# Moving the state-space tables behind a norm, the extra expert place to another unit, and three gate groups into the second attention's loop

### Which function is being tuned?

```python
def first_block(x, mem, ...):
    h = rms_norm(x, mix_norm_g[l])
    ...                                   # convolution and dilated attention
    x = x + mixed @ w_out[l]
    h = rms_norm(x, xattn_norm_g[l])
    m = rms_norm(mem, mem_norm_g[l])
    x = x + memory_cross_attention(h, m, w_xq[l], w_xk[l], w_xv[l], w_xo[l])
    h = rms_norm(x, moe_norm_g[l])
    x = x + hierarchical_moe(h, ...)      # 32 experts, inner width 512
    ...

def second_block(x, ...):
    h = _rmsnorm(x, norm_mix_g[l])
    z = h @ w_in[l]
    q, k, v, f, u_ssm, g_attn, g_ssm = jnp.split(z, splits, axis=-1)
    ...
    y_attn = _forgetting_attention(q, k, v, f + b_forget[l]).reshape(b, s, D_ATTN)
    y_ssm = _s5(u_ssm, ssm_A_re[l], ssm_A_im[l], ssm_log_dt[l], ...)
    mixed = (jax.nn.sigmoid(g_attn) * (y_attn @ w_proj_attn[l])
             + jax.nn.sigmoid(g_ssm) * (y_ssm @ w_proj_ssm[l]))
    x = x + mixed @ w_out[l]
    x = x + _hier_moe(_rmsnorm(x, norm_ffn_g[l]), ...)   # 32 experts, inner width 256
    ...
```

### Which lines change?

1. The tables' DVE instructions move from the scalars into a function of their own behind the norm, at the head of the cross attention's DVE program. The tables lie in another tile, so the query copies no longer wait for their store; the sine comes behind the sixth of those copies; POOL stores the tables behind H and G; ACT waits for the stores before it ends the stage.
2. The extra expert place holds the second unit (first experts) or the third (second experts), one in either stage, where the second experts had two. Waits and load order follow.
3. Three gate groups are made inside the second attention's loop, one product a step, in bank 7, and copied out by ACT; the products with V use bank 6 alone. The fourth group comes near the end of the loop.

```diff
@@ mem_act
-            act.wait_ge(S("sp_tab"), 1)
-            nc.scalar.activation(tab_cs, tab_cs, ACT.Sin).then_inc(S("tab_sin"), 1)
...
-        tab_cs = work[:, 0:2 * SS * CH].rearrange("p (a s n) -> p a s n", a=2, n=CH)
+        tab_cs = spare[:, 1024:1024 + 2 * SS * CH].rearrange("p (a s n) -> p a s n", a=2, n=CH)
@@ s5_scalars_dve (28 lines of the tables go to s5_tables_dve, unchanged but for the scratch tile)
-            L(dve.tensor_scalar(v(7), v(2), float(STEPS), None, ALU.mult))
...
-            dve.sem_inc(S("tab_sin"), 1)
@@ s5_matrices_pool
                 if u == T - 1:
                     resnorm_pool("n5", T - 1, T)
-                    pool.wait_ge(S("tab_sin"), 2)
-                    pool.dma_start(Km[:, 0:2 * SS * CH], work[:, 0:2 * SS * CH]).then_inc(S("tab_out"), 16)
-                    pool.dma_start(Km[:, 2 * SS * CH:3 * SS * CH], junk2[:, :]).then_inc(S("tab_out"), 16)
...
+            pool.wait_ge(S("tab_sin"), 2)
+            pool.dma_start(Km[:, 0:2 * SS * CH], spare[:, 1024:1024 + 2 * SS * CH]).then_inc(S("tab_out"), 16)
+            pool.dma_start(Km[:, 2 * SS * CH:3 * SS * CH], junk2[:, :]).then_inc(S("tab_out"), 16)
             pool.wait_ge(S("g_late"), 4)
-            pool.wait_ge(S("tab_out"), 32)
@@ s5_late_dve
-            dve.wait_ge(S("tab_out"), 32)
@@ xattn_act
-            act.wait_ge(S("tab_out"), 32)
             for f in range(KD):
                 act.wait_ge(S("q5_sum"), since("q5_sum") + f + 1)
                 nc.scalar.mul(qx(f), ps[:, f, :], -XSCALE)
+                if f == 5:
+                    act.wait_ge(S("sp_tab"), 1)
+                    nc.scalar.activation(tab_cs, tab_cs, ACT.Sin).then_inc(S("tab_sin"), 1)
+            act.wait_ge(S("tab_out"), 32)
             end_stage("act", act)
@@ xattn_dve
+            s5_tables_dve(dve)
             s5_late_dve(dve)
@@ experts
+        def turn_of(ff, at):
+            return at if at < extra_unit(ff) else at - 1
+        def unit_in_front(ff, at):
+            turn = turn_of(ff, at) - n_places(ff)
+            return turn if turn < extra_unit(ff) else turn + 1
...
-            for at in range(n_places(ff) + n_extra(ff), len(UNITS)):
-                unit_eaten(sp, m, at - n_places(ff))
+            for at in range(n_places(ff) + 1, len(UNITS)):
+                unit_eaten(sp, m, unit_in_front(ff, at))
                 load(at)
@@ fox_pe
-                if i in (N2 + 1, N2 + 4):
-                    mix_first(pe, (i - N2) // 4)
+                if 8 <= i < 8 + 9 * GATES_IN_LOOP and (i - 8) % 9 < KD:
+                    gate_product(pe, *divmod(i - 8, 9))
+                if i == N2 + 4:
+                    mix_first(pe, 3)
...
-                    if hp >= 2:
-                        pe.wait_ge(S("f2_out"), since("f2_out") + hp - 1)
+                    if hp:
+                        pe.wait_ge(S("f2_out"), since("f2_out") + hp)
...
-            for i in (2, 3):
-                mix_first(pe, i)
@@ fox_act
+                if i >= 15 and (i - 15) % 9 == 0 and (i - 15) // 9 < GATES_IN_LOOP:
+                    g = (i - 15) // 9
+                    act.wait_ge(S("mx_sum"), since("mx_sum") + g + 1)
+                    nc.scalar.copy(sg[:, g, :], ps[:, 7, :]).then_inc(S("fox_out"), 1)
...
+        def gate_product(pe, g, k):
+            if k == 0:
+                if g == 0:
+                    arrived(pe, "ga0")
+                pe.wait_ge(S("fox_out"), since("fox_out") + 12 + g)
+            last = nc.tensor.matmul(ps[:, 7, :], weight("ga0")[:, k, g * P:g * P + P], hT[:, k, :], start=k == 0,
+                                    stop=k == KD - 1)
+            if k == KD - 1:
+                last.then_inc(S("mx_sum"), 1)
```

More of the change, by code:

```diff
@@ L46 @@
 PLACES2 = 18
-EXTRA1 = 1
-EXTRA2 = 2
+EXTRA_UNIT1 = 1
+EXTRA_UNIT2 = 2
 IN_HALVES = (6, 7)
@@ L131, in shared_semaphores @@
                                   ("fox", 12), ("mx", 32), ("r8", 8))),
-                         ("out", (("g1", 24), ("m4", 22), ("fox", 12)))):
+                         ("out", (("g1", 24), ("m4", 22), ("fox", 15)))):
         base = 0
@@ L154, in shared_semaphores @@
     for i in range(PLACES1):
-        shared[f"w9_{i}"] = (f"w6_{i}", 16 * len(range(i + EXTRA1, 3 * NE, PLACES1)) + 16 * (i in IN_HALVES))
+        shared[f"w9_{i}"] = (f"w6_{i}", 16 * len(range(i, 3 * NE - 1, PLACES1)) + 16 * (i in IN_HALVES))
     shared["w9_x0"] = ("w6_x0", 16)
@@ L173, in recycled_semaphores @@
              "x_zero", "ysT_out", "glu_done", "fox_qn", "fox_placed_act", "fox_placed_dve", "f2_norm", "f2_bias", "f2_norm_pool",
-             "gelu", "gelu_in", "gelu_tanh", "w9_x1") + tuple(f"w9_{i}" for i in range(PLACES1, PLACES2))
+             "gelu", "gelu_in", "gelu_tanh") + tuple(f"w9_{i}" for i in range(PLACES1, PLACES2))
     earlier = ("raw_ready", "rot_c_ready", "swap_used", "rotated", "conv_tap", "conv_turned", "conv_done",
@@ L177, in recycled_semaphores @@
                "halves_set", "a1_norm_act", "id_in", "mem_in", "sp_ra", "sp_sin", "x5_max", "x5_norm",
-               "g_ready", "gt_turned", "gt_out", "ks_ready", "sp_done", "tab_sin", "g_late")
+               "g_ready", "gt_turned", "gt_out", "ks_ready", "sp_done", "tab_sin")
     assert len(later) == len(earlier)
@@ L1191, in s5_matrices_pool, with s5_tables_dve, L @@
                 pool.dma_start(Tm[s // 2, :, :, s % 2, 32 * s:256], KS[:, :, 0:256 - 32 * s]).then_inc(S("t_out"), 16)
+        def s5_tables_dve(dve):
+            def L(i):
+                link("dve", dve, i)
+            v = lambda i: sc[:, i, :]
+            L(dve.tensor_scalar(v(7), v(2), float(STEPS), None, ALU.mult))
+            L(dve.tensor_scalar(v(4), v(7), 1.0 / TWO_PI, ROUND, ALU.mult, ALU.add))
+            L(dve.tensor_scalar(v(4), v(4), -ROUND, None, ALU.add))
+            for c in split_two_pi():
+                L(dve.scalar_tensor_tensor(v(7), v(4), -c, v(7), ALU.mult, ALU.add))
+            L(dve.tensor_scalar(v(8), v(7), 3072.0, None, ALU.add))
+            L(dve.tensor_scalar(v(8), v(8), -3072.0, None, ALU.add))
+            L(dve.tensor_tensor(v(16), v(7), v(8), ALU.subtract))
+            full = [P, SS, CH]
+            chunk = row("iota_chunk").unsqueeze(1).to_broadcast(full)
+            fl = lambda w: w.rearrange("p a b -> p (a b)")
+            tc, ts = tab_cs[:, 0], tab_cs[:, 1]
+            turn = junk[:, :].rearrange("p (s n) -> p s n", n=CH)
+            L(dve.tensor_tensor(ts, v(8).unsqueeze(2).to_broadcast(full), chunk, ALU.mult))
+            L(dve.tensor_scalar(fl(turn), fl(ts), 1.0 / TWO_PI, ROUND, ALU.mult, ALU.add))
+            L(dve.tensor_scalar(fl(turn), fl(turn), -ROUND, None, ALU.add))
+            for c in split_two_pi():
+                L(dve.scalar_tensor_tensor(fl(ts), fl(turn), -c, fl(ts), ALU.mult, ALU.add))
+            L(dve.tensor_tensor(turn, v(16).unsqueeze(2).to_broadcast(full), chunk, ALU.mult))
+            L(dve.tensor_tensor(ts, ts, turn, ALU.add))
+            L(dve.tensor_scalar(fl(turn), fl(ts), math.pi / 2, -TWO_PI, ALU.is_gt, ALU.mult))
+            L(dve.scalar_tensor_tensor(fl(tc), fl(ts), math.pi / 2, fl(turn), ALU.add, ALU.add))
+            L(dve.tensor_scalar(fl(tc), fl(tc), -math.pi, math.pi, ALU.max, ALU.min))
+            L(dve.tensor_scalar(fl(ts), fl(ts), -math.pi, math.pi, ALU.max, ALU.min))
+            dve.sem_inc(S("sp_tab"), 1)
+            dve.wait_ge(S("sp_exp"), 3)
+            L(dve.tensor_copy(tab_r, v(15).unsqueeze(2).to_broadcast(full)))
+            L(dve.memset(tab_r[:, :, 0:1], 0.0))
+            dve.sem_inc(S("tab_sin"), 1)
         def s5_late_dve(dve):
@@ L1817, in build @@
         yb = work[:, 6 * D:8 * D].rearrange("p (a n) -> p a n", a=4)
-        gb = work[:, 8 * D:8 * D + 512].rearrange("p (a n) -> p a n", a=2)
+        gb = work[:, 9 * D:9 * D + 512].rearrange("p (a n) -> p a n", a=2)
         hb = work[:, 8 * D + 512:9 * D].rearrange("p (a n) -> p a n", a=2)
-        hTb = work[:, 9 * D:9 * D + 512].rearrange("p (a c s) -> p a c s", a=2, c=2)
+        hTb = work[:, 8 * D:8 * D + 512].rearrange("p (a c s) -> p a c s", a=2, c=2)
         turned_x = ps[:, 2:4, :].rearrange("p a (b s) -> p (a b) s", s=P)
@@ L1847, in n_places, with extra_unit @@
             return PLACES1 if ff == FF1 else PLACES2
-        def n_extra(ff):
-            return EXTRA1 if ff == FF1 else EXTRA2
+        def extra_unit(ff):
+            return EXTRA_UNIT1 if ff == FF1 else EXTRA_UNIT2
+        def turn_of(ff, at):
+            return at if at < extra_unit(ff) else at - 1
         def place_index(ff, at):
-            return (at - n_extra(ff)) % n_places(ff)
+            return turn_of(ff, at) % n_places(ff)
+        def unit_in_front(ff, at):
+            turn = turn_of(ff, at) - n_places(ff)
+            return turn if turn < extra_unit(ff) else turn + 1
         def unit_signal(m, ff, at):
-            return f"w{m}_x{at}" if at < n_extra(ff) else f"w{m}_{place_index(ff, at)}"
```

(58 more changed lines are left out.)

### What does the profiler show before the change?

One profiled execution on the slowest core, in us unless ns is written; L12 is line 12 of the kernel. 1 busy time (PEld: TensorE's weight loads), 2 busy tenths in 40 slices (PEclk: granted clock), 3 DMA queues, 4 the chain that ended last, 5 costly groups with the idle time before them and its releaser, 6 DMA issues.

```text
span 1852.9 us, 22834 instructions
## 1 busy us (share of the span) xinstructions
PE 1635.0 (88%) x9132; PEld 894.5 (48%) x9132; DVE 541.8 (29%) x1235; ACT 330.4 (18%) x708; POOL 394.5 (21%) x378
## 2 busy tenths in 40 slices
PE   7999999898998998777777779998999998899775
PEld 4445665344545554333333336444444444677543
DVE  3865555662333310100101024425200115311110
ACT  3003542212221000000000020314300012011110
POOL 0221442874201111111111100034101001133222
PEclk9999999999998999999999989999999998999998
DMA  8233111244647999999999685730051167799994
GB/s 311 89 125 114 46 46 57 97 176 176 220 183 279 405 418 414 418 420 416 418 417 418 274 261 140 206 114 23 1 113 68 46 277 281 296 397 395 403 394 154
DMA packets 104185, 440.34 MB, mean 238 GB/s; under 512 B 16440, under 2 KB 24152, under 8 KB 77584
## 3 DMA queue, kind: packets, MB, share of 16 engines
q1 hardware_dynamic: 76448, 390.26, 54.5%
q0 software_dynamic: 18464, 30.76, 6.0%
q10 hardware_dynamic: 9168, 17.84, 2.6%
HBM read 414.13 MB, written 40.91 MB: 246 GB/s over the span
## 4 chain that ended last, share of the span: by engine, by line
PE 54%; DMA 28%; DVE 6%; POOL 5%; issue 3%; ACT 2%; SPq 1%; PEldq 0%; ACTq 0%; PEld 0%; DVEq 0%; POOLq 0%
PE ps L274 24%; DMA ring<-in_w 18%; PE ps L1905 8%; PE ps L1439 5%; DMA ring<-in_w_expert_up 5%; PE ps L1921 3%; PE ps L752 2%; PE ps L2429 2%; DMA kept<-in_w_expert_up 1%; DMA kept<-in_w_expert_down 1%; PE ps L807 1%; PE ps L840 1%; PE ps L757 1%; PE ps L855 1%; SPq L2097 1%
## 5 line engine op out<-in xcount | busy, mean ns | idle before, releaser
L1905 PE MATMUL ps<-ring,work 128*64 128x128 f32 (+1 forms) x2848 | 256.1, 329 | 46.4 <-DMA ring<-in_w 27.4
L274 PE MATMUL ps<-kept,ring 128*128 128x512 f32 x640 | 276.9, 593 | 3.6 <-ACT kept L538 1.3
L1905 PEld LDWEIGHTS ps<-ring,work 128*64 128x64 f32 x2848 | 175.5, 137 | 131.7 <-DMA ring<-in_w 45.3
L274 PEld LDWEIGHTS ps<-kept,ring 128*128 128x128 f32 x640 | 120.9, 190 | 156.2 <-issue 153.2
L2030 DVE TENSOR_TENSOR work<-work,ps 128x256 f32<-128x256 f32 (+1 forms) x64 | 22.7, 354 | 509.1 <-PE ps L1905 504.8
L1921 PE MATMUL ps<-ring,work 128*64 128x512 f32 x544 | 132.7, 624 | 37.4 <-DMA ring<-in_w 26.2
L2069 POOL DMA_INDIRECT hres<-work,rowdst x33 | 51.7, 1567 | 416.4 <-ACT work L1996 402.0
L1905 PE MATMUL ps<-kept,work 128*64 128x256 f32 (+1 forms) x1280 | 116.4, 330 | 22.2 <-DMA kept<-in_w 15.5
L274 PE MATMUL ps<-ring,kept 128*128 128x512 f32 (+1 forms) x320 | 125.1, 550 | 0.6 <-PE ps L274 0.6
L1905 PEld LDWEIGHTS ps<-kept,work 128*64 128x64 f32 x1280 | 79.8, 137 | 62.6 <-DMA kept<-in_w 24.2
L1986 ACT ACTIVATE work<-ps 128x256 f32<-128x256 f32 (+1 forms) x64 | 21.2, 331 | 454.7 <-PE ps L1905 454.7
(11 more groups left out here) (468 smaller groups left out, 1985.7 us busy)
## 6 DMA issues: line engine op xcount, KB each, us to landing
ring<-in_w SPq DMA_DIRECT2D x65, 2048.0 KB
kept<-in_w SPq DMA_DIRECT2D x28, 2048.0 KB
ring<-in_w_in SPq DMA_DIRECT2D x13, 2048.0 KB, 14.7
ring<-in_w_expert_down SPq DMA_DIRECT2D x24, 1024.0 KB, 26.0
ring<-in_w_expert_gate SPq DMA_DIRECT2D x23, 1024.0 KB, 17.2
ring<-in_w_expert_up SPq DMA_DIRECT2D x23, 1024.0 KB, 25.0
kept<-in_w_expert_gate SPq DMA_DIRECT2D x10, 1024.0 KB
kept<-in_w_expert_down SPq DMA_DIRECT2D x10, 1024.0 KB
```

Source lines behind the costliest of these rows:

```text
L274: last = nc.tensor.matmul(out_, l, r, start=i == 0, stop=i == len(pairs) - 1)
L1905: last = nc.tensor.matmul(dst[64 * hf:64 * hf + 64, :], xT[:, k, :], view[:, k * ff + hf * hw:k * ff + hf * hw + hw], start=k == 0, stop=k ...
```

### What were the times without the change?

| what | value |
|---|---|
| median of three runs | 1861.09 us (1857.83 to 1861.43) |
| the profiled execution | 1854.81 us, span 1852.9 us |
| PE busy | 1635.0 us, 88% of the span |
| DVE, ACT, POOL busy | 541.8, 330.4, 394.5 us |
| mean granted clock of TensorE | 0.971 of full speed |
| DVE, tables L1068 to L1096 | from 323.1 to 344.8 us |
| PE, query projections | from 382.4 to 438.1 us |
| PE, second attention's loop and the first four gate groups | about 1271 to 1344 us |

### What was predicted before the run?

PE was taken to bound the kernel in both places where the change acts most. Tables +9, gates -5 and extra place -1 summed to +3 us, giving 1864 us, 8 in 10 between 1855 and 1871.

### Did it help?

The edit saved 0.50% of the run time.

The changed kernel takes 1849.75 us (median of four runs, 1849.14 to 1851.66); beside it the kernel before took 1860.80 us (1857.83 to 1861.43). The ratio of the runs is 0.9950, 95% interval 0.9935 to 0.9964, which is 7 to 12 us: faster, by more than the measurement is uncertain. 1864 us, and slower rather than faster, had been forecast.

The account below looks back on a forecast made before the run.

Parts of the forecast that it names:

- moving the tables behind the norm loses: Around the first cross attention: its loop begins at about 449 us, 10 us later, for a net 9 us slower.
- PE's 7.3 us wait for the norm goes: Ahead of the first cross attention: PE's 7.27 us wait for the first normalized rows should go, as the tables leave that path.
- the clock behind the pause: At the start of the cross attention's loop: the clock after PE's long idle stretch may cost 2 us.
- the landing time of 11.9 us: Table stores: from issue to landing they took 11.9 us in the kernel before; their landing was put at 448.
- the delay comes from the stores' landing behind POOL's matrices: End of the stage before the attention loop: POOL's matrix work ends at 434.5, and ACT waits for the stores' landing at 448.
- 5 us for the gates in the loop: Second attention's loop: three gate groups fill the short gaps, of 8.6 us idle in 50; not all fillable, 5 us gained.
- the extra place is worth up to 1 us: Expert stages: no gain in the first; in the second, earlier releases offset one place fewer, up to 1 us gained.
- The sum and its sign: Whole kernel: +9 - 5 - 1 = +3 us, so slower; slower by over 0.2% had a chance of 0.38.

### Why was the prediction wrong?

The change makes the kernel faster because three gate groups, spread one product a step through the second attention's loop, fill PE's short waits there and hold its clock up. In two traces, before and after, the stretch from the first scores to the end of the mixing fell from 221.0 to 210.5 us: 6.8 us of idle time and 3.7 us of busy time at the higher clock. From the first scores to the last mixing addition, the five kernels traced with the gates in the loop have 209.1 to 209.2 us, the three without 219.6 to 220.5. With the gate groups alone the kernel took 1849.6 us against 1855.3. The moved tables give back about 7 us of the gain, and the extra expert place does at most 1 us.

- **That moving the tables behind the norm loses: right, nearly in size.** It was forecast that PE's 7.3 us wait for the norm goes and that a longer one comes for the table stores, with the attention loop beginning 10 us later and 9 us lost in net. PE began the query projections 8.7 us earlier, waited 18.7 us behind them, and DVE's first step of the loop came 10.2 us later (450.3 for 440.1, the lower clock behind the pause included). 3.1 us came back up to the first experts, as the load of the matrices H from DRAM is no longer late, so 7.1 us were lost. Of the terms, the clock behind the pause was put at 2 us and cost 0.9 (PE was 9.3 us late at its first step and 10.2 at its first use of H), and the landing time of 11.9 us taken from the kernel before was really 11.0: it was read at DVE's next instruction, which waits for POOL there. With the tables alone moved the kernel took 1863.1 us against 1855.3; with the tables alone put back it took 1845.9 us against 1850.5 for the whole change (six runs each, which overlap).
- **That the delay comes from the stores' landing behind POOL's matrices: right.** POOL issued them at 434.7 us, and 434.5 had been forecast; with the stores alone issued at 421.6 PE's wait was 0.7 us. The expert loads beside them count as much: the stores took 13.4 us to land with 4 MB of loads in flight and 5.5 us with none. What the forecast didn't say is that POOL's matrices hold a second thing up, the load of H: with early stores PE waited 9.6 us for that. That kernel's first experts began at 591.3 us, against 590.4 to 593.4 in the kernels with the tables unmoved, so with POOL's work in this order the moved tables bring nothing of the 8.7 us they save ahead of the projections.
- **The term that failed: 5 us for the gates in the loop.** The stretch gave 10.5. Two errors make it up. The forecast took some of the 8.6 us of gaps as not fillable, because ACT and PE would wait for each other at each group; that wait is 0.2 us, PE's waits there fell from 8.9 to 2.4 us, and idle time fell by 6.8 us instead of 5. And it left the clock out: in the loop with gaps PE was granted 0.92 of its full clock, in the filled one 1.00, and PE's busy time fell by 3.7 us, most of it the clock's (0.08 of 41.6 us is 3.3, an estimate). The window of 50 us that the forecast was read from had shown the low clock, 0.93, and no term was made of it.
- **That the extra place is worth up to 1 us: it fits, too small to be shown by times.** Alone it measured a ratio of 1.0009 (interval 0.9992 to 1.0027). From first to last gate activation the second experts take 230.6 to 232.2 us in the five traces with the new place, mean 231.5, and 232.3 to 232.6 in the three with the old, mean 232.4; the first experts take 456.0 to 456.4 with it and 456.4 to 456.7 without.
- **The sum and its sign.** With the measured terms it is +7.1 - 10.4 and about -1: 4 to 5 us faster, instead of 3 slower. A second comparison of the whole change gave 6.3 us (ratio 0.9963, interval 0.9948 to 0.9977). The first one's 11 us are more than the traces hold; the kernel before, unaltered, had medians from 1855.3 to 1860.8 us in three comparisons. Of the 14 us between the forecast's 1864 and the measured 1849.8, some 8 are the sign and size of the change, and the rest is that scatter of the starting point.

What stays open: the gates alone gained 5.9 us over the whole kernel (interval 3 to 9), less than the 10.4 of their stretch. In the five traces with gates in the loop the stretch from the last mixing addition to the second experts' first activation takes 96.9 to 99.2 us, mean 98.5, and in the three without 97.1 to 97.4. That may be 1.3 us given back; its cause wasn't found, and the rest is within the scatter. A second trace of the changed kernel, with the same 10.5 us in the stretch and the same wait for the stores, was only 1.5 us shorter than the trace of the kernel before instead of 5.4: single traces scatter by some 4 us outside the stretches that the change explains.

The Trainium skill, page "TensorE: Matmul & The Clock Gate", section "A second HAM failure mode: psum-queue depth-cycling", says that short idle spells between groups of matmuls can make PE's clock swing between its two levels, at a cost in throughput; its case is a bf16 kernel. This float32 case agrees: in the loop with gaps of up to 1.4 us one run of scores takes 1.65 us at two places and 0.92 at two others, with a gap of 1.09 us before one of either kind, and in the filled loop it takes 0.92 at all four; the mean granted clock of the loop is 0.92 and 1.00.

### What carries over to other kernels?

When a loop of small steps leaves an engine idle in many short gaps, price the filling with two terms: the idle time, of which pieces about as long as a step's gap filled three quarters here (waits of 8.9 us became 2.4), and the clock that the gaps had cost, read from the granted clock of the stretch. When work is moved off the path to a norm, follow its last store to what waits for it, ask which loads will be in flight beside it, and then ask what stands next behind the same queue: here the store took 13.4 us beside loads and 5.5 without, and taking the first wait away showed a second of 9.6 us behind the same POOL work. Before a difference of half a per cent is explained, split the traces into stretches, take more than one trace of a kernel, and see how much of the difference comes again.

### What did the runs show of the hardware?

- With gaps of 0.2 to 1.4 us between small matmuls, 8.9 us in a loop of 41.6, the loop's mean granted clock was 0.92 in two traces and 0.88 in a third; the same loop with its gaps filled had 1.00 in all five traces. The same gap of 1.09 us had matmuls at full and at lowered clock behind it.
- After a pause of 18.7 us the next 2.7 us ran at a granted clock of 0.50, the lower level of 1.2 GHz: 2.07 us for what takes 1.13. After a pause of 7.3 us the same was seen: 1.97 us for eight transposes that take 1.04 us with no wait before them.
- A POOL addition or product of 128 x 288 took 0.69 us alone and mostly 1.68 us beside DVE's two-input table arithmetic of 128 x 1024, 1.63 us each. The Trainium skill, page "Advanced Engine Details and Errata", section "GPSIMD Details", notes that the Pool engine shares a read and a write interface with DVE and conflicts with DVE instructions that have two SBUF inputs; the rows fit that. Moved, the tables slowed a later part of POOL's work instead, and its matrices ended at 434.1 us for 436.4 before, though the norm came 7 us earlier.
- Table stores of 1.5 MB landed in 5.5 us with no other transfer in flight, in 11.0 us beside two weight loads of 2 MB in the kernel before, and in 13.4 us beside 4 MB of expert loads and the first load of H, with the DMA engines 97% busy at 371 GB/s.
